# A hybrid attention and SSM decoder layer on one Trainium2 core: SSM stage, output projection and feed-forward in one block

## The chip, the cores and the metric

The kernel runs on one core of one Trainium2 chip. The metric is the device time in microseconds of one execution. The engines are called PE (TensorE), DVE (VectorE), ACT (ScalarE), POOL (GpSimd) and SP (SyncE, which issues DMAs here). Each has its own instruction stream and works through it in order; they meet through semaphores.

## What is computed

One layer over 1032 tokens together: 1024 of a prompt and 8 single new tokens of a sample group. `NSA` is an attention with compressed, selected and window branches, `ssm` a diagonal complex state-space scan over 32 groups of 16 channels. The change touches what follows the attention:

```python
y_ssm, h_re, h_im = ssm_scan(u, None, None, p)
x = x + jnp.concatenate([o_nsa, ssm_glu(y_ssm, p)], axis=-1) @ p['w_out']
x, conv_state = ffn_block(x, conv_hist, p)

def ssm_glu(y, p):
    z = jax.nn.gelu(y) @ p['w_glu'] + p['b_glu']
    za, zb = jnp.split(z, 2, axis=-1)
    return za * jax.nn.sigmoid(zb)
```

`w_glu` is 512 x 1024, `w_out` 1024 x 1024, the feed-forward has 2 x 2816 columns up and 2816 rows down. All is float32.

## The kernel before

Activations lie transposed: 128 channels on the partitions, 1032 tokens along the free dimension, so 1024 channels are 8 blocks. A matmul takes 344 tokens (`TG`), and three of them cover the tokens. Every float32 product of the later stages is made of three: both operands are split into a rounded upper part (ACT or POOL rounds by a copy) and a remainder (DVE or POOL subtracts), and upper x upper, upper x remainder and remainder x upper are added up in PSUM. One output block of the projection is thus 8 x 3 x 3 = 72 matmuls.

The kernel is a row of stages, each a `nc.Block()` with one program for each engine. All engines meet at the end of a block. The stages around the change:

- `stage_turn_attention` (L1773) turns the attention's result into `mixT` blocks 0 to 3.
- `stage_ssm` (L1839). SP loads the small tables, the Toeplitz blocks `TZ` and `x`, and later `w_glu`. PE makes the scan's inputs (L1937), DVE runs the scan (L2106 to L2126), PE makes y in eight banks (L1966 to L1991; the semaphore `y_ready` counts the batches of banks that are done), ACT applies gelu, PE turns y, and ACT and DVE split it into `g_up` and `g_rest`. Then comes the gated unit (GLU): for each of four output blocks b, PE makes the gate half (z = 1, banks 4 to 6) and the value half (z = 0, banks 0 to 2), 36 matmuls each (L2015). ACT takes the sigmoid of the gate (L2079, semaphore `sigm`), and DVE multiplies into `mixT` block 4 + b (L2158, `glu_out`). Between sigmoid 0 and 1 ACT copies out the end states and issues four stores (L2083 to L2089). PE may start gate b when sigmoid b - 1 is done, and value b when product b - 1 is done.
- `stage_ffn` (L2290) begins with the projection (`WOut`, L2176). SP loads `w_out` in four quarters of 256 columns (L2199) and then the first up-projection weights (L2348). ACT rounds the eight mix blocks into `mix_low` and `mix_high` (L2230) with the first two weight blocks between (L2228). DVE subtracts (`mix_rest`, L2259), POOL makes the weights' remainder (L2246). PE then runs eight products of 72 matmuls (L2214), in banks 0 to 2 for even and 4 to 6 for odd d, into which DVE adds x (L2264); `wo_split` holds two blocks. After that come the mean square, its root on ACT (L253), the scaling, and the loop of 22 steps of the feed-forward.

Memory is laid out by hand: `at(name, shape, type, offset)` puts a tile at an offset of each partition, and tiles of different stages share addresses.

## Time and profile before

| | us |
|---|---|
| median of 3 runs | 1873.81 (1873.04 to 1878.04) |
| the profiled execution, its time | 1878.63 |
| its span, first to last instruction | 1876.9 |
| PE busy | 1733.2 (92%) |
| DVE busy | 934.7 (50%) |
| ACT busy | 564.2 (30%) |
| POOL busy | 343.2 (18%) |
| mean granted clock of PE, as a share of 2.4 GHz | 0.954 |

The span is shorter than the time by the 1.7 us that lie around it. Busy shares are means over stages with different limits; what a change in one place is worth must be read from the waits of that place. The granted clock has two levels, 1.00 (2.4 GHz) and 0.50 (1.2 GHz); a mean between them says how much of a stretch was spent at either. PE's instructions overlap, so a busy PE is not PE at its peak.

### The profile page before, as it was taken

To read this page: it belongs to the slowest core of one execution; us is meant where nothing else is said; L and a number is where in the kernel's file an instruction comes from. 1 tells how busy PE (TensorE), PEld (TensorE's weight loads), DVE (VectorE), ACT (ScalarE), POOL (GpSimd) and SP (SyncE) were. 2 spreads that over 40 slices of the span, in tenths; PEclk is the share of its full clock that TensorE was granted. 3 is DMA by queue.
4 is the path that set the end of the run, shared out by engine and by line. 5 is a ranking of instruction groups with operands and counts; after the bars stand their busy time and mean duration, and the time that the engine had idled before them with its cause. 6 is when DMAs were issued, how large, how long until landed. Compare 5 with 4: busy or idle time off the path is not lost. (4 is left out here: it accounts for less than half of the span.)

```text
span 1876.9 us, 27213 instructions
## 1 busy us (share of the span) xinstructions
PE 1733.2 (92%) x10864; PEld 1493.9 (80%) x10864; DVE 934.7 (50%) x1591; ACT 564.2 (30%) x874; POOL 343.2 (18%) x288
## 2 busy tenths in 40 slices
PE   5999999948989999877979899999999999999988
PEld 4655889935556555457979899999999999999978
DVE  3356216756553545218231446555655565556544
ACT  4001115634543444311132233222222232222232
POOL 0000100031213121211125022212222222122210
PEclk8999999959999999887989899999999999999988
DMA  6312516411325235355040111211212112112102
GB/s 247 62 62 76 221 47 231 153 56 46 102 79 180 71 102 187 99 177 155 4 127 1 42 34 34 67 34 35 65 34 62 39 34 67 34 37 63 34 12 96
DMA packets 90957, 155.16 MB, mean 83 GB/s; under 512 B 15574, under 2 KB 68350, under 8 KB 88526
## 3 DMA queue, kind: packets, MB, share of 16 engines
q1 hardware_dynamic: 77008, 93.13, 15.4%
q0 software_dynamic: 13056, 59.77, 9.5%
q10 hardware_dynamic: 816, 1.18, 0.2%
q8 instruction: 54, 0.88, 0.2%
q14 instruction: 23, 0.19, 0.0%
HBM read 133.61 MB, written 24.83 MB: 84 GB/s over the span
## 5 line engine op out<-in xcount | busy, mean ns | idle before, releaser
L2396 PE MATMUL ps<-h_up,w_split 128*128 128x344 f32 x2112 | 399.6, 321 | 7.5 <-DVE h_rest L2558 5.7
L2568 DVE TENSOR_TENSOR xT<-ps,xT 128x688 f32<-128x688 f32 x352 | 228.4, 691 | 290.6 <-PE ps L2396 275.5
L2396 PEld LDWEIGHTS ps<-h_up,w_split 128*128 128x128 f32 x2112 | 345.4, 189 | 9.0 <-issue 3.6
L2396 PE MATMUL ps<-gated,wd_split 128*128 128x344 f32 x1584 | 260.2, 322 | 0.9 <-ACT last_row L2510 0.9
L2396 PEld LDWEIGHTS ps<-gated,wd_split 128*128 128x128 f32 x1584 | 252.9, 189 | 1.6 <-issue 1.1
L2396 PE MATMUL ps<-h_rest,w_split 128*128 128x344 f32 x1056 | 225.1, 321 | 0.4 <-ACT wd_split L2506 0.4
L2396 PEld LDWEIGHTS ps<-h_rest,w_split 128*128 128x128 f32 x1056 | 179.4, 189 | 0.7 <-ACT wd_split L2506 0.7
L2576 DVE SCALAR_TENSOR_TENSOR cv<-hu,ccol,cv 128x1024 f32<-128x1024 f32 x88 | 143.3, 1628 | 16.5 <-ACT cv L2484 10.7
L2482 ACT ACTIVATE hu<-ps 128x1032 f32<-128x1032 f32 x44 | 45.4, 1033 | 322.6 <-PE ps L2396 322.6
L2522 POOL TENSOR_TENSOR w_split<-w_raw,w_split 128x1024 fp32r<-128x1024 f32 x44 | 106.2, 2413 | 145.7 <-ACT w_split L2468 145.7
L1662 DVE TENSOR_REDUCE top<-ps 128x1 f32<-128x384 f32 (+4 forms) x124 | 71.3, 586 | 119.3 <-PE ps L1287 63.5
L478 PE MATMUL ps<-w_kvg,mixT 128*128 128x396 f32 (+1 forms) x288 | 96.8, 496 | 0.0
L1575 POOL DMA_INDIRECT unit<-in_cache_kv_sel,rows x64 | 60.4, 944 | 187.7 <-PE ps L1386 97.8
L1287 PE MATMUL ps<-kT,q_up 128*128 128x128 f32 (+3 forms) x336 | 73.5, 308 | 15.8 <-DVE kc L1639 11.2
L1287 PEld LDWEIGHTS ps<-kT,q_up 128*128 128x128 f32 x336 | 62.3, 203 | 31.1 <-issue 12.5
L2543 POOL TENSOR_TENSOR wd_split<-wd_raw,wd_split 128x1024 fp32r<-128x1024 f32 x22 | 54.9, 2496 | 166.1 <-ACT wd_split L2506 166.1
L478 PEld LDWEIGHTS ps<-w_kvg,mixT 128*128 128x128 f32 (+1 forms) x288 | 51.0, 179 | 42.9 <-issue 7.8
L1320 PE MATMUL ps<-q_up,kT 128*128 128x512 f32 x132 | 69.3, 525 | 12.5 <-POOL q L1592 9.9
L896 PE MATMUL ps<-rowsT,w_c 128*128 128x128 f32 (+1 forms) x576 | 76.2, 276 | 1.6 <-ACT rowsT L965 1.3
L896 PEld LDWEIGHTS ps<-rowsT,w_c 128*128 128x128 f32 x576 | 69.8, 192 | 3.4 <-issue 3.4
L945 DVE COPY rowsT<-ps 64x256 f32<-64x256 f32 (+1 forms) x144 | 59.4, 413 | 21.9 <-PE ps L887 19.9
L484 PE MATMUL ps<-w_qu,mixT 128*128 128x256 f32 (+1 forms) x288 | 70.1, 404 | 0.0
(457 smaller groups left out, 2556.8 us busy)
## 6 DMA issues: line engine op xcount, KB each, us to landing
w_raw<-in_w_up SPq DMA_DIRECT2D x44, 512.0 KB, 5.7
wd_raw<-in_w_down SPq DMA_DIRECT2D x22, 512.0 KB, 3.5
unit<-in_cache_kv_win POOLq DMA_DIRECT2D x16, 512.0 KB, 4.6
x_kept<-xT SPq DMA_DIRECT2D x1, 4128.0 KB, 24.6
xT<-x_kept SPq DMA_DIRECT2D x1, 4128.0 KB
xtok<-in_x_prompt SPq DMA_DIRECT2D x2, 2048.0 KB, 8.0
w_qu<-in_w_in SPq DMA_DIRECT2D x2, 2048.0 KB, 8.6
w_out_sb<-in_w_out SPq DMA_DIRECT2D x4, 1024.0 KB, 11.1
```

The costliest lines, as they stand in the source:

```text
L478: mm = pe.matmul(k.ps[0:n, bank + c, 0:KVH], hT[:, a, t * P:t * P + n], k.w_kvg[:, a, c * KVH:(c + 1) * KVH], **on)
L484: mm = pe.matmul(k.ps[0:n, bank + c, 0:256], tokens, k.w_qu[:, a, c * 256:c * 256 + 256], **on)
L896: mm = pe.matmul(k.ps[:, 4 + 2 * (j % 2) + h, x * P:x * P + n], k.w_c[:, x, 2 * quad + a].rearrange("p r e -> p (r e)"), k.rowsT[:, f % 4, ...
L945: ins = copy(k.rowsT[HD * s2:HD * s2 + HD, f % 4, h, :, 0:n], rows[:, s2, :, 0:n])
L1287: mm = pe.matmul(out, k.q_up[:, g % 2, h0 + h, :], k.kT[:, br, kvh, b0 * P:(b0 + nb) * P], start=True, stop=b0 not in masks)
L1320: pe.matmul(out, first, k.q_up[:, g % 2].rearrange("p h q -> p (h q)"), start=True, stop=False)
L1575: pool.indirect_dma_start(unit, None, pages, bass.IndirectOffsetOnAxis(ap=k.rows4[:, f, NH2 * n + bb:NH2 * n + bb + 1], axis=0)).then_inc( ...
L1662: dve.tensor_reduce(to, s, AX.X, ALU.max).then_inc(reduced, 1)
L2396: mm = pe.matmul(k.ps[:, bank + c, 0:TG], w(wn), x(xn)[:, c * TG:c * TG + TG], start=start and m == 0, stop=stop and m == 2)
L2522: pool.tensor_tensor(k.w_split[:, z, 1], k.w_raw[:, z], k.w_split[:, z, 0].bitcast(F32), ALU.subtract).then_inc(w_rest, 1)
L2568: dve.tensor_tensor(x[:, part], k.ps[:, bank + part.start:bank + part.stop, 0:TG], x[:, part], ALU.add).then_inc(added, 1)
L2576: dve.scalar_tensor_tensor(k.cv[:, z, 0:SEQ], k.hu[:, z, 1 - n:SEQ + 1 - n], w, k.cv[:, z, 0:SEQ], ALU.mult, ALU.add)
```

## The change

The stage of its own for the SSM goes. Its five programs become functions that the feed-forward's block calls first, so the engines no longer meet between the GLU and the projection; semaphores alone order them. In detail:

- SP asks for quarters 0 and 1 of `w_out` once all y banks are done, and for quarters 2 and 3 after the GLU, behind the first up-projection weights. `w_out_sb` holds two quarters instead of four (a ring); quarter q waits for the remainders of its predecessor's blocks.
- ACT rounds mix blocks 0 and 1 and weight block 0 between its end-state stores and sigmoid 1, and mix blocks 2 and 3 and weight block 1 before sigmoid 2. DVE subtracts the same mix blocks after GLU products 0 and 1. Blocks 4 to 7 follow after the GLU; `mix_high`, which holds their rounded parts, now lies where the GLU's weights were.
- Even products of the projection use banks 4 to 6, odd ones 0 to 2. Product 0 waits for the last sigmoid, product 1 for the last GLU product.
- On ACT, the copy of the convolution state (L2463) is now issued ahead of the SSM's work, and the load of the final norm's gain (L2464) behind the root of the mean square. ACT's wait for the end-state stores at the end of its SSM program goes; the end of the kernel waits for them as before.
- `sig` moves by 2 x 1032 floats. The work on each engine is otherwise the same, in the same order.

```diff
@@ ssm_programs, scalar @@
         for b in range(1, 4):
+            if b < 3:
+                w_out.round_mix(act, 2 * b - 2)
+                w_out.round_mix(act, 2 * b - 1)
+                w_out.round_weights(act, b - 1)
             sigmoid(b)
-            act.wait_ge(ssm_out, 64)
@@ ssm_programs, vector @@
         for b in range(4):
             dve.wait_ge(sigm, b + 1)
             dve.wait_ge(glu, b + 1)
             dve.scalar_tensor_tensor(k.mixT[:, 4 + b].rearrange("p (c t) -> p c t", c=3), k.ps[:, 0:3, 0:TG],
...
+            if b < 2:
+                w_out.rest_of_mix(dve, 2 * b)
+                w_out.rest_of_mix(dve, 2 * b + 1)
@@ plan_w_out @@
-    k.mix_low, o = at("mix_low", [P, KD // 2, TOK], F32R, k.off_u)
+    k.mix_high, _ = at("mix_high", [P, KD // 2, TOK], F32R, k.off_u)
-    k.w_out_sb, o = at("w_out_sb", [P, KD, D_MODEL], F32, k.off_wd)
+    k.w_out_sb, o = at("w_out_sb", [P, 2, KD, 2 * P], F32, k.off_kv + 4 * TOK * 4)
     k.wo_split, o = at("wo_split", [P, 2, 2, KD, P], F32R, o)
-    k.mix_high, o = at("mix_high", [P, KD // 2, TOK], F32R, o)
+    k.mix_low, o = at("mix_low", [P, KD // 2, TOK], F32R, o)
@@ WOut @@
+    def load(self, sp, q):
         k = self.k
+        if q >= 2:
+            sp.wait_ge(self.w_rest, 2 * q - 2)
+        sp.dma_start(k.w_out_sb[:, q % 2], k.dram["w_out"][0].rearrange("(a p) n -> p a n", p=P)[:, :, 2 * P * q:2 * P * (q + 1)]
+                     ).then_inc(self.w_in[q], 16)
+
+    def round_mix(self, act, a):
+        if a >= KD // 2:
+            act.wait_ge(self.k.glu_out, a - KD // 2 + 1)
+        if a == KD // 2:
+            act.wait_ge(self.k.glu_done, 4)
+        act.activation(self.mix_up(a), self.k.mixT[:, a], ACT.Copy).then_inc(self.m_upper, 1)
+
+    def rest_of_mix(self, dve, a):
+        dve.wait_ge(self.m_upper, a + 1)
+        dve.tensor_tensor(self.k.mix_rest[:, a], self.k.mixT[:, a], self.mix_up(a).bitcast(F32), ALU.subtract).then_inc(self.m_split, 1)
+
+    def round_weights(self, act, d):
+        act.wait_ge(self.w_in[d // 2], 16)
+        if d >= 2:
+
+            act.wait_ge(self.product, d - 1)
+        act.activation(self.k.wo_split[:, d % 2, 0], self.columns(d), ACT.Copy).then_inc(self.w_upper, 1)
+
+    def bank(self, d):
+        return 4 - 4 * (d % 2)
@@ WOut.tensor @@
             if d >= 2:
                 pe.wait_ge(self.added, d - 1)
+            elif d == 1:
+                pe.wait_ge(k.glu_out, 4)
+            else:
+                pe.wait_ge(k.sigm, 4)
@@ WOut.scalar @@
-        for a in range(KD):
-            act.activation(self.mix_up(a), k.mixT[:, a], ACT.Copy).then_inc(self.m_upper, 1)
-            if a in (1, 3):
-                upper(a // 2)
+        for a in range(KD // 2, KD):
+            self.round_mix(act, a)
@@ stage_ffn, sync @@
-            w_out.sync(sp)
+            ssm_sync(sp)
+            sp.wait_ge(k.y_ready, 4)
+            w_out.load(sp, 0)
+            w_out.load(sp, 1)
+            sp.wait_ge(k.glu_done, 4)
             load_up(0, 0, a_in)
             load_up(0, 1, g_in)
+            w_out.load(sp, 2)
+            w_out.load(sp, 3)
             sp.wait_ge(w_out.product, KD)
@@ stage_ffn, scalar @@
             act.dma_start(k.dram["s_ffn_conv"][0, :, 0], k.dram["state_ffn_conv"][0, :, 1]).then_inc(hist_out, 16)
-            act.dma_start(k.gain_row[:], k.dram["norm_final"].partition_broadcast(P)).then_inc(hist_out, 16)
...
+            ssm_scalar(act)
             w_out.scalar(act, lambda z: upper(0, z, (a_in, g_in)[z]))
+            act.dma_start(k.gain_row[:], k.dram["norm_final"].partition_broadcast(P)).then_inc(hist_out, 16)
```

## Rows read from the trace of the kernel before

**Rows 1.** The page, part 1: busy us, share of the span, instructions.

```profile
PE 1733.2 (92%) x10864; PEld 1493.9 (80%) x10864; DVE 934.7 (50%) x1591; ACT 564.2 (30%) x874; POOL 343.2 (18%) x288
```

**Rows 2.** Table of stretches: us, busy of each engine, PE clock, DMA share, GB/s.

```profile
core 0: us, PE busy (x) PEld busy (x) DVE busy (x) ACT busy (x) POOL busy (x), PEclk, DMA share, GB/s
...
943.20:954.50 11.30, 0.01 (x1) 0.04 (x1) 5.23 (x4) 5.61 (x6) 2.35 (x1) 0.66 0.77 260
954.50:960.50 6.00, 6.00 (x21) 6.00 (x22) 6.00 (x4) 4.13 (x5) 2.84 (x1) 0.50 1.10 346
960.50:968.80 8.30, 8.30 (x55) 8.30 (x54) 2.90 (x3) 0.00 (x0) 0.00 (x0) 1.00 0.46 114
968.80:1048.00 79.20, 79.20 (x506) 79.20 (x505) 8.63 (x7) 15.75 (x15) 33.43 (x14) 1.00 0.00 1
...
1064.70:1069.20 4.50, 4.49 (x16) 4.50 (x17) 4.50 (x5) 2.12 (x2) 0.00 (x0) 0.50 0.00 0
...
1106.60:1111.00 4.40, 4.40 (x18) 4.40 (x19) 1.13 (x2) 2.28 (x2) 0.19 (x1) 0.61 0.76 229
1150.00:1800.00 650.00, 650.00 (x4119) 649.93 (x4118) 380.62 (x497) 180.44 (x170) 145.21 (x95) 1.00 0.15 44
```

**Rows 3.** Waits, 843 to 1060: who waited for whom, us in total, times, longest.

```profile
PE ps L2214 <- POOL wo_split L2246: 11.4, 1, 11.4
...
ACT wo_split L2228 <- DMA w_out_sb<-in_w_out: 2.8, 1, 2.8
```

**Rows 4.** Timeline of DVE, 898 to 965: start, us, line, operation [idle before <-releaser].

```profile
931.88 1.29 DVE L2158 SCALAR_TENSOR_TENSOR mixT<-ps,vcol,sig 128x1032 f32<-128x1032 f32 x1 [10.05 <-PE ps L2015]
943.22 1.29 DVE L2158 SCALAR_TENSOR_TENSOR mixT<-ps,vcol,sig 128x1032 f32<-128x1032 f32 x1 [10.05 <-PE ps L2015]
947.21 2.38 DVE L2259 TENSOR_TENSOR mix_rest<-mixT,mix_low 128x1032 fp32r<-128x1032 f32 x2 [2.69 <-ACT mix_low L2230]
952.95 5.88 DVE L2259 TENSOR_TENSOR mix_rest<-mixT,mix_low 128x1032 fp32r<-128x1032 f32 x2 [3.35 <-ACT mix_low L2230]
958.75 4.65 DVE L2259 TENSOR_TENSOR mix_rest<-mixT,mix_high 128x1032 fp32r<-128x1032 f32 x4
```

**Rows 5.** Timeline of ACT and its DMA issues (ACTq), 898 to 965.

```profile
903.00 1.13 ACT L2079 ACTIVATE sig<-ps,vcol 128x1032 f32<-128x1032 f32 x1 [4.81 <-PE ps L2015]
...
909.39 0.36 ACT L2084 ACTIVATE ends<-ps 128x256 f32<-128x256 f32 x1
...
911.10 0.45 ACTq L2089 DMA_DIRECT2D out_s_ssm_im<-ends  x1
914.79 1.12 ACT L2079 ACTIVATE sig<-ps,vcol 128x1032 f32<-128x1032 f32 x1 [5.04 <-PE ps L2015]
...
946.12 2.02 ACT L2230 ACTIVATE mix_low<-mixT 128x1032 fp32r<-128x1032 f32 x2 [7.51 <-issue]
950.90 1.06 ACT L2228 ACTIVATE wo_split<-w_out_sb 128x1024 fp32r<-128x1024 f32 x1 [2.77 <-DMA w_out_sb<-in_w_out]
```

**Rows 6.** Timeline of POOL, 898 to 965.

```profile
952.04 2.35 POOL L2246 TENSOR_TENSOR wo_split<-w_out_sb,wo_split 128x1024 fp32r<-128x1024 f32 x1 [51.22 <-ACT wo_split L2228]
```

**Rows 7.** Timeline of SP's DMA issues (SPq), 898 to 965.

```profile
944.79 6.70 SPq L2199 DMA_DIRECT2D w_out_sb<-in_w_out  x4
```

**Rows 8.** The tile w_out_sb: its four loads, from issue to landing.

```profile
DMA to landing us min/median/max: 6.1/11.1/14.0
```

**Rows 9.** Timeline of DVE, 965 to 1090: the first output product taken up.

```profile
968.87 1.23 DVE L2264 TENSOR_TENSOR xT<-ps,xT 128x1032 f32<-128x1032 f32 x1 [5.47 <-PE ps L2214]
```

**Rows 10.** Timeline of PE, 825 to 898: state rows, last y batch.

```profile
836.26 0.69 PE L1928 MATMUL ps<-ident,hrow 128*128 128x128 f32 x2 [2.35 <-DMA hrow<-in_state_ssm_im]
...
883.33 3.84 PE L1991 MATMUL ps<-CW,H 64*128 64x128 f32 x64 [1.09 <-DVE H L2124]
```

**Rows 11.** Timeline of ACT, 965 to 1090: the root and what follows.

```profile
1053.29 0.21 ACT L253 ACTIVATE stat<-stat 128x9 f32<-128x9 f32 x1 [1.58 <-DVE stat L248]
1059.84 1.03 ACT L322 ACTIVATE factor_ffn<-ps 128x1032 f32<-128x1032 f32 x1 [6.34 <-PE ps L316]
```

More of the change, by code:

```diff
@@ new lines, in tensor, with open_bank, inputs @@
+        mm.then_inc(ys_ready, 1)
+        pe.wait_ge(tz_in, 16 * CH)
+        pe.wait_ge(s_read, 2)
+        pe.wait_ge(bus_read, 1)
+        def open_bank(bank):
+            pe.matmul(k.ps[:, bank, :], k.identb[:], k.mask_new[:, 0:1].broadcast_to([P, 512]), start=True, stop=False)
+        def inputs(g):
+            return pe.matmul(k.ps[:, 2 * (g // 8) + g % 2, g // 2 % 4 * P:g // 2 % 4 * P + P], k.uc[:, g, :], k.TZ[:, g, :],
+                             start=False, stop=False)
+        for bank in range(4):
+            open_bank(bank)
@@ L2256, in vector @@
         k = self.k
[L2257 to L2259 removed]
+        for a in range(KD // 2, KD):
+            self.rest_of_mix(dve, a)
         dve.wait_ge(k.x_back, 16)
```

499 lines of the change are left out of this document (238 added, 261 removed).

## The prediction

> **What bounds the kernel now.** I read four views in this order: the page's busy shares, the table of stretches around the change, the waits of those stretches, and the timelines of each engine across the hand-over. TensorE (PE) is busy 92% of the span, so the time is PE's work, PE's clock and PE's holes [rows 1]. In the feed-forward loop there is no hole at all: 650 us of 650, at full clock [rows 2]. The largest hole in the part that the diff touches stands between the gated unit (GLU) and the output projection. From 943.2 to 954.5 PE does nothing: 0.01 us busy in 11.3 us. Then it works for 6.0 us at a granted clock of 0.50, the lower level of 1.2 GHz, and only from 960.5 at 1.00, 2.4 GHz [rows 2]. The waits say who ended the hole: PE's first product waited 11.4 us for POOL's remainder of the first weights, and ahead of that ACT waited 2.8 us for the DMA of w_out [rows 3].
>
> The timelines give the chain inside the hole. DVE's last GLU product starts at 943.22 and takes 1.29 us [rows 4]; the stage ends, and only then is w_out asked for, at 944.79 [rows 7]. ACT rounds two mix blocks from 946.12, and rounds the first weights at 950.90, when they have come [rows 5]. POOL subtracts from 952.04 for 2.35 us [rows 6], which ends at 954.39, and PE starts. So the hole is not work that must stand there; it is w_out's load, rounding and remainder, none of which needs the GLU's result.
>
> **The change, part by part.**
>
> *What is removed.* The last GLU product is taken up by DVE at 943.22 [rows 4], the first output product at 968.87 [rows 9]: 25.65 us from one to the other. What PE has to do between is one product of 72 matmuls. Seven such products run in the steady stretch of 79.20 us [rows 2], so 11.31 us each; the GLU's pair of 72 takes 11.34 (from 931.88 to 943.22) [rows 4]. If PE goes from one into the other, 25.65 - 11.31 = 14.3 us leave the path. The other way round gives the same: the hole of 11.3 us, and half of the 6.0 us at half clock, 3.0 us [rows 2], together 14.3. The stage's end and start lie inside the hole and are not counted again.
>
> *Can the first product start at once?* It now uses banks 4 to 6, which the last sigmoid frees, and its first four blocks are the attention's half. Needed are therefore one quarter of w_out, two rounded and subtracted weight blocks, and blocks 0 to 3 of the mix, all during the GLU. SP asks for quarters 0 and 1 when the last y bank is done: that batch starts at 883.33 and takes 3.84 us, so 887.2 [rows 10]. Landing took up to 14.0 us when four quarters and more traffic were under way together [rows 8], so 901 at the latest. ACT then has, after sigmoid 0 (903.00) and the copies of the end states (909.39), four DMA issues, the last from 911.10 to 911.55 [rows 5]. Two roundings of the mix at 1.01 us and one of the weights at 1.06 us [rows 5] follow: 911.55 + 3.08 = 914.6. Sigmoid 1 began at 914.79 before [rows 5], so it is not late, or by some tenths; PE needs it only when it begins the third pair at 931.88 - 11.34 = 920.5, and the sigmoid takes 1.12 us, so 4.6 us are spare. The second portion, again 3.08 us, follows sigmoid 1 and is over by 919.0; the next sigmoid is due 11.3 us after the former. POOL does its two subtractions of 2.35 us [rows 6] by 917.0 and 921.4; it has no other work there. DVE's four subtractions stand between GLU products that are 11.34 us apart: the first two end at about 914.9, the others follow the product of 920.5 and end near 924.3, at 1.19 us each (2.38 for two; 4.65 for four later) [rows 4]. All of this costs nothing, since its cover is the GLU, 11.3 us a step, against 3.1 us on ACT, 2.4 on POOL and 2.4 on DVE. Without that cover it would cost the hole of before.
>
> *The half that stays behind.* Blocks 4 to 7 can only be rounded after the last GLU matmul, at 943.1, as their place held the GLU's weights. ACT has block 4 at 944.2. DVE does its last GLU product first, until 944.5, then block 4 until 945.7 and one more each 1.2 us: 946.9, 948.1, 949.3. PE reaches block 4 after 36 of 72 matmuls, 943.1 + 5.7 = 948.8, and the next ones 1.41 us apart, so block 7 at 953.0. The least slack is 3.0 us. Cost nothing; if it ran out, PE would stop briefly inside the product.
>
> *The later weights.* The rest of the projection keeps its order: ACT and POOL split block d+2 after product d. The ring of two adds two waits on SP. Quarter 2 is asked for after the GLU, behind 1 MB of w_raw; landing in 14 us at worst [rows 8], 957, and ACT wants it after product 3, at 943.1 + 34 = 977. Quarter 3 waits for the remainder of block 3, about 943.1 + 22.6 + 3.5 = 969, lands by 983, and is wanted after product 5, at 1000. Behind SP's wait nothing is queued that is due before product 8. Nothing.
>
> *The DMAs that are moved on ACT.* The copy of the convolution state, 176 KB, now goes out as the SSM stage starts, on ACT ahead of its first copy. PE waited there for the state rows by DMA (2.35 us, until 836.26) [rows 10], and that chain leads to everything in the stage, so a delay counts. No row shows this overlap. From below the cost is nothing, since ACT's own first copy ends long before PE goes on; a gain is excluded, as nothing is taken away there. From above it is the 176 KB read and written again at the 346 GB/s that the engines moved in a full stretch [rows 2], 2 x 0.5 = 1.0 us. I take 0.5. The broadcast of the final gain is moved behind the root: ACT is free from 1053.50 to 1059.84 [rows 11], an issue takes 0.45 (911.10 row) [rows 5]: nothing, with 5 us of cover.
>
> *Sum.* 14.3 - 0.5 = 13.8 us. The profiled execution took 1878.63 us, with a span of 1876.9 and 1.7 around it: 1864.8 by its own time, 1863.1 of span. It is the slowest of those shown, as their median is 1873.81, so the forecast against the median is **1860.0 us**.
>
> *What is late next.* Everything after the last product hangs on it by semaphores and moves as a whole. What need not repeat is the clock: PE ran 4.5 us at 0.50 from 1064.7 on and some of the 4.4 us from 1106.6 (mean 0.61) [rows 2], after short holes. At half clock these cost 2.2 and some 1.7 us. Either may come out shorter or longer once the preceding work stands elsewhere in time. So the likeliest case has a range of its own of 1857 to 1864.
>
> **A rule weighed against the trace.** DVE's subtractions of the mix took 2.38 us for two while POOL was idle, and 5.88 us for two while POOL subtracted weights (952.04) [rows 4, 6]; the longer one must have been over 3.4 us if the shorter kept its 1.2, and the clean price is back at 1.16 for each of the four from 958.75. The change puts more such pairs side by side, which speaks against it. The Trainium skill ("SBUF — State Buffer", section "Who interferes with whom") says that a DVE instruction with two SBUF inputs and a GpSimd instruction that reads SBUF exclude each other through a shared port, the first one holding it for its whole length. The trace agrees as far as it goes. By that rule the two subtractions between GLU steps would each wait at most one POOL subtraction of 2.35 us, which the 11.3 us of cover hides; the sum stays.
>
> **The rivals.**
>
> *A, contention at the hand-over.* If DVE's subtractions of blocks 4 to 7 ran at 3.4 us each, as the one beside POOL, they would end at 947.9, 951.3, 954.7 and 958.1. The last PE group of 9 matmuls would end at 958.1 + 1.4 = 959.5 instead of 954.4, some 5 us lost: **1865**. It is the rule above in the place where there is no cover. Against it: POOL's next subtraction waits for ACT's block 2, which waits for product 1, so POOL is idle from 921 to 955.
>
> *B, slower than before: ACT stands in front of its own sigmoid.* The wait for w_out's first quarter is now queued on ACT ahead of sigmoid 1, and PE waits for that sigmoid. It decides from the time at which the quarter lands: until 920.5 - 1.1 - 1.1 = 918.3 nothing is lost, 31 us after the request; from there each us is a us of the end, and the gain is used up at 45 us, the bound of measurement passed at 51 us. Landing at 52 us gives 1860.0 + 21 = **1881**. Against it: no load of this size took over 14.0 us [rows 8], and the DMA engines stood idle through the GLU. For it: only that SP may reach the request late, as it is in order.
>
> *C, the gain is given back.* Something bound to fixed time (x, the up-projection's weights, the history rows) could turn out to be the end of the wait at the start of the feed-forward: **1870 to 1874**. Against: the loads there are asked for by product 8 or earlier than before, and the steady loop has no slack that could swallow anything, as PE is never idle in it.
>
> *D, the hand-over keeps a hole* because the first product still needs something of the GLU. The banks say no: the last sigmoid is due half a pair, 5.7 us, before the GLU's end and takes 1.1. If a hole of 3 to 8 us stayed with a lower clock after it: **1865 to 1871**.
>
> **How the numbers follow.** Forecast 0.84, A 0.05, D 0.04, C 0.04, B 0.03. The runs of before lie between 1873.04 and 1878.04, so a median of the new kernel may also sit a few us off the sum. The range that should hold the time 8 times in 10 is 1856 to 1866: the likeliest case with its clock stretches and the spread of the runs, the unknown DMA cost of 0 to 1 us, and A. A measurement can tell 0.3%, 5.6 us, from no change. Faster by more than that: forecast, A, three quarters of D and a quarter of C, 0.93; within it: 0.04; slower: 0.03.
>
> **What would show each step.** In the profile of the changed kernel, DVE's first output product should be taken up 11.3 to 11.6 us after the last GLU product (25.65 before), at about 955; no row in which PE waits for POOL's wo_split; clock 1.00 from the GLU through the eight products; four roundings of mix_low and two of wo_split on ACT before 920, each sigmoid at its old distance; the quarters 0 and 1 landed by about 900; mix_rest of blocks 4 to 7 at 1.2 us each. The start of the SSM stage shows the DMA's cost as a later first bu matmul (0 to 1 us). I am wrong if PE stands over 1 us anywhere between the third sigmoid and product 1, if the GLU steps become longer than 11.4 us, or if the span after product 8 is not the old one within about 3 us.

## The result, and the profile of the kernel after

The changed kernel takes 1866.76 us (median of 20 runs, 1860.12 to 1874.44), the kernel before in the same comparison 1876.2 us (20 runs, 1871.54 to 1884.44). The ratio is 0.9952, with a 95% interval of 0.9942 to 0.9962. That is 9.4 us in the medians (8.9 in the means) where 13.8 were forecast. The time forecast, 1860.0, and its upper bound, 1866, are both too low. The base moved as well: the three runs that the forecast stood on had a median of 1873.81, the 20 have 1876.2. So 2.4 us of the miss of 6.8 are the base, and 4.4 are the size of the gain.

The page's busy times, as in [rows 1]:

```profile
PE 1734.5 (93%) x10863; PEld 1496.8 (80%) x10864; DVE 932.1 (50%) x1591; ACT 563.9 (30%) x874; POOL 344.1 (18%) x288
```

The work is the same, so what can have changed is PE's holes and its clock. The table of stretches (us, busy time of each engine, PE's granted clock, DMA share, GB/s) shows that the one in question is gone [rows 2]:

```profile
core 0: us, PE busy (x) PEld busy (x) DVE busy (x) ACT busy (x) POOL busy (x), PEclk, DMA share, GB/s
283.00:299.00 16.00, 16.00 (x88) 16.00 (x88) 4.74 (x15) 4.30 (x15) 0.97 (x1) 0.50 0.74 276
...
905.00:948.20 43.20, 43.20 (x277) 43.11 (x276) 11.68 (x14) 10.95 (x12) 6.10 (x3) 1.00 0.02 4
948.20:959.50 11.30, 11.30 (x74) 11.30 (x73) 5.86 (x5) 3.93 (x4) 0.00 (x0) 1.00 0.63 187
959.50:1038.80 79.30, 79.30 (x507) 79.30 (x505) 8.63 (x7) 15.73 (x15) 33.46 (x14) 1.00 0.04 14
```

PE runs from the GLU through all eight products without a gap, at 1.00. The timeline of DVE across the hand-over (start, us, line, operation, idle before it and its releaser), as in [rows 4, 9]:

```profile
925.52 1.29 DVE L2155 SCALAR_TENSOR_TENSOR mixT<-ps,vcol,sig 128x1032 f32<-128x1032 f32 x1 [5.45 <-PE ps L2012]
926.73 2.37 DVE L2214 TENSOR_TENSOR mix_rest<-mixT,mix_low 128x1032 fp32r<-128x1032 f32 x2
...
948.21 1.29 DVE L2155 SCALAR_TENSOR_TENSOR mixT<-ps,vcol,sig 128x1032 f32<-128x1032 f32 x1 [10.06 <-PE ps L2012]
949.42 4.65 DVE L2214 TENSOR_TENSOR mix_rest<-mixT,mix_high 128x1032 fp32r<-128x1032 f32 x4
959.55 1.23 DVE L2283 TENSOR_TENSOR xT<-ps,xT 128x1032 f32<-128x1032 f32 x1 [5.47 <-PE ps L2242]
```

From the last GLU product (948.21) to the first output product (959.55) it is 11.34 us; it was 25.65. This is the 14.3 us of the forecast. ACT's timeline, as in [rows 5]:

```profile
916.59 2.02 ACT L2210 ACTIVATE mix_low<-mixT 128x1032 fp32r<-128x1032 f32 x2 [1.86 <-issue]
918.52 1.04 ACT L2221 ACTIVATE wo_split<-w_out_sb 128x1024 fp32r<-128x1024 f32 x1
919.77 1.12 ACT L2074 ACTIVATE sig<-ps,vcol 128x1032 f32<-128x1032 f32 x1 [0.21 <-PE ps L2012]
```

The sigmoid at 919.77 waited 0.21 us for PE, not PE for it. POOL's two remainders start at 919.64 (2.69 us) and 923.83 (2.41 us), and w_out's quarters land in 4.8 to 8.3 us, where 14 had been allowed.

Where, then, is the rest? I cut both profiled executions at the same pieces of work. The span went from 1876.9 to 1865.3, so 11.6 us are to be shared out:

| from ... to | before | after | change |
|---|---|---|---|
| start to the copy of `mixT` ahead of the SSM | 827.66 | 832.37 | +4.7 |
| ... first operation of the scan | 18.87 | 19.34 | +0.5 |
| ... last GLU product | 96.69 | 96.50 | -0.2 |
| ... first output product | 25.65 | 11.34 | -14.3 |
| ... eighth output product | 79.21 | 79.27 | +0.1 |
| ... end | 828.8 | 826.5 | -2.3 |

The gain of the hand-over is there; 4.7 us of it are given away in the first row, where both programs are the same. Nearly all of that comes up in one place: from DVE's `kcp` memset (279.81 in before, 280.66 in after) to its first `kcs` operation (305.30 and 310.65) before needs 25.5 us and after 30.0. In the profiled execution of after PE was granted 0.50, the level of 1.2 GHz, from 283 to 299, busy all the time (first row of the table of stretches); just ahead of it, at 281.9, PE had stood 1.28 us for ACT. The kernel before in the same stretch:

```profile
283.00:299.00 16.00, 14.72 (x139) 14.37 (x139) 10.16 (x32) 7.86 (x23) 0.97 (x1) 1.00 0.73 281
```

At 1.00 the engine gets through 139 matmul records where at 0.50 there are 88. Is this chance, or does it come with the program? And is it all? One pair of traces can't say.

### The profile page after: what moved, and what is told of

Its sections match the earlier page's. It is cut to its first block and busy times, and to the rows that moved or that the text cites. A ratio compares the mean times of both kernels' runs of the same rounds, so it can differ in the third digit from the quotient of the medians.

```text
span 1865.3 us, 27202 instructions
## 1 busy us (share of the span) xinstructions
PE 1734.5 (93%) x10863; PEld 1496.8 (80%) x10864; DVE 932.1 (50%) x1591; ACT 563.9 (30%) x874; POOL 344.1 (18%) x288
## 5 line engine op out<-in xcount | busy, mean ns | idle before, releaser
L2607 DVE SCALAR_TENSOR_TENSOR cv<-hu,ccol,cv 128x1024 f32<-128x1024 f32 x88 | 142.5, 1619 | 16.4 <-ACT cv L2513 10.7
L1287 PE MATMUL ps<-kT,q_up 128*128 128x128 f32 (+3 forms) x336 | 74.4, 312 | 15.2 <-DVE kc L1639 10.6
L896 PE MATMUL ps<-rowsT,w_c 128*128 128x128 f32 (+1 forms) x576 | 82.5, 291 | 1.4 <-ACT rowsT L965 1.3
L1320 PE MATMUL ps<-q_up,kT 128*128 128x512 f32 x132 | 70.5, 534 | 12.4 <-POOL q L1592 9.9
L896 PEld LDWEIGHTS ps<-rowsT,w_c 128*128 128x128 f32 x576 | 76.2, 207 | 3.0 <-issue 3.0
```

Of the source, the lines that this page charges most:

```text
L896: mm = pe.matmul(k.ps[:, 4 + 2 * (j % 2) + h, x * P:x * P + n], k.w_c[:, x, 2 * quad + a].rearrange("p r e -> p (r e)"), k.rowsT[:, f % 4, ...
L1287: mm = pe.matmul(out, k.q_up[:, g % 2, h0 + h, :], k.kT[:, br, kvh, b0 * P:(b0 + nb) * P], start=True, stop=b0 not in masks)
L1320: pe.matmul(out, first, k.q_up[:, g % 2].rearrange("p h q -> p (h q)"), start=True, stop=False)
L2607: dve.scalar_tensor_tensor(k.cv[:, z, 0:SEQ], k.hu[:, z, 1 - n:SEQ + 1 - n], w, k.cv[:, z, 0:SEQ], ALU.mult, ALU.add)
```

## The experiments

Theory 1, that of the forecast: the merged hand-over is worth 14.3 us, and the copy of the convolution state at the start of the SSM stage costs 0 to 1. Rivals: (2) the moved copy costs more than that; (3) the gain is given back behind the hand-over (rival C of the prediction); (4) it is the clock of single executions, and means over more runs come out at 13.8. All differences of means below are to the kernel before on the same chip; a range in brackets is the ratio's 95% interval, and a ± stands for the 95% interval of a difference between two kernels on one chip. Different rows were in part run on different chips.

**The changed kernel again** (no edit):

> The changed kernel once more. Its first trace lost nothing at the hand-over (11.34 us from the last GLU product to the first output product, 25.65 before), while the times moved by some 9 us and not 13.8. Theory 1: the moved copy of the convolution state delays the start of the SSM stage, by 0.3 us in that trace but by 4 to 5 us in the mean: then this trace shows the first use of the scan inputs (DVE L2103) well over 19.3 us after the first mixT copy (L1796; 18.9 before). Theory 2: the stages that the change does not touch differ from execution to execution by some us through the stretches of low clock, and the true gain is the local 14 us or near it: then the local numbers repeat within 0.3 us, while the start of the first mixT copy moves by several us (827.7 and 832.4 in the two traces so far), and the ratio to before comes out at 0.9925. Theory 3: the hand-over has a hole in other executions: more than 11.6 us between the two products here.

> The changed kernel, for comparison in this group. Theory 1: ratio 0.9945 to 0.9955, as the copy takes 4 to 5 of the 14 us. Theory 2: 0.992 to 0.9935. Both expect 11.34 us between the last GLU product and the first output product, and 3.2 us of idle time at L1925.

> The changed kernel again, on the chip of the next kernel. In all three profiles of it so far PE has a low-clock stretch near 283 us, so that the first copy of mixT comes at 831.5 to 832.4 us instead of 825 to 828.5, and from there to the first output product it is 127.2 to 127.9 us, against 125.0 to 125.3 with the copy not ahead of the state rows. If the low stretch belongs to the execution: it can be absent here (first copy by 828), and the profiled run would then be at 1863. If it belongs to this program: present again, 831.5 to 832.4. Either way 127.2 to 128.1 us to the first output product, and a mean 8.5 to 10.5 us below the kernel before.

Measured: 6 runs, -10.3 us (0.9932 [0.9912, 0.9953]); 12 runs, -9.3 us (0.995 [0.9934, 0.9966]); 6 runs, -9.1 us (0.9949 [0.9934, 0.9964]). With the first comparison that is -9.2 us over 44 runs. Each trace has 11.34 us at the hand-over, and each has the low clock near 283 (0.50, 0.57, 0.58 and 0.50 from 283 to 299). The last of them:

```profile
283.00:299.00 16.00, 16.00 (x88) 16.00 (x87) 4.69 (x14) 4.49 (x15) 0.97 (x1) 0.50 0.75 283
```

So repeated runs don't come out at 13.8.

**The hand-over alone undone, in the merged program.** The early load and the splits during the GLU go back behind it:

```diff
-            if b < 3:
-                w_out.round_mix(act, 2 * b - 2)
-                w_out.round_mix(act, 2 * b - 1)
-                w_out.round_weights(act, b - 1)
             sigmoid(b)
+        act.wait_ge(glu, 4)
+        for b in range(1, 3): ...the same three lines...
...
-            sp.wait_ge(k.y_ready, 4)
+            sp.wait_ge(k.glu_done, 4)
             w_out.load(sp, 0)
             w_out.load(sp, 1)
```

> The changed kernel with its early work undone: w_out's quarters 0 and 1 are asked for after the GLU, and all eight mix blocks and both weight blocks are rounded after it. The programs stay joined. If the 14.3 us come from the early work alone: a hole of about 9 to 11 us (one block boundary less than the 11.3 of before), the lower clock after it for about 6 us, and a time 1 to 3 us under before, ratio 0.9985 to 1.000. If joining the programs is worth much by itself: a hole under 6 us and a ratio near 0.997.

Measured: 12 runs, +2.0 us (1.0008 [0.9991, 1.0025]), where 1 to 3 us less than before had been expected. ACT waits for the load and DVE's subtractions lengthen beside POOL, as in the kernel before (lines of ACT, then DVE):

```profile
950.24 1.06 ACT L2219 ACTIVATE wo_split<-w_out_sb 128x1024 fp32r<-128x1024 f32 x1 [2.87 <-DMA w_out_sb<-in_w_out]
```

```profile
945.42 1.29 DVE L2156 SCALAR_TENSOR_TENSOR mixT<-ps,vcol,sig 128x1032 f32<-128x1032 f32 x1 [10.05 <-PE ps L2012]
952.28 5.87 DVE L2212 TENSOR_TENSOR mix_rest<-mixT,mix_low 128x1032 fp32r<-128x1032 f32 x2 [3.28 <-ACT mix_low L2208]
968.06 1.23 DVE L2281 TENSOR_TENSOR xT<-ps,xT 128x1032 f32<-128x1032 f32 x1 [5.34 <-PE ps L2240]
```

The hand-over is 22.64 us here, 3.0 less than in before, because quarters 0 and 1 alone are asked for first; and yet the kernel is 2.0 us over before. The early load with the splits is worth 2.0 + 9.2 = 11.2 us in the mean (12.3 ± 3.6 against the changed kernel on the same chip), and 22.64 - 11.34 = 11.3 in the trace. So, as closely as the runs can say, the hand-over's gain arrives at the end, and (3) falls: nor is the stretch behind the products longer (826.5 us against 828.8). What is left of the change cost 3.0 + 2.0 = 5.0 us in these runs.

**The copy moved behind the root**, beside the gain's load:

```diff
-            act.dma_start(k.dram["s_ffn_conv"][0, :, 0], ...).then_inc(hist_out, 16)
...
             w_out.scalar(act, lambda z: upper(0, z, (a_in, g_in)[z]))
+            act.dma_start(k.dram["s_ffn_conv"][0, :, 0], ...).then_inc(hist_out, 16)
             act.dma_start(k.gain_row[:], ...).then_inc(hist_out, 16)
```

> The changed kernel, with the copy of the convolution state issued behind the root of the mean square, beside the gain's load, and not ahead of the SSM. Theory 1 (the copy at the SSM's start costs 4 to 5 us): 1862, ratio 0.9925, that is 4 to 5 us less than r_after. Theory 2 (it costs the 0.3 us of the trace): within 1 us of r_after in its comparison, and 0.3 us less from the first mixT copy to the last GLU product (115.84 in the changed kernel, 115.56 before).

> e_conv_late once more, the changed kernel with the copy behind the root. It was 5 us under r_after in one comparison whose intervals just touch (0.9904 and 0.9932). Theory 1: again 4 to 6 us under r_after2, ratio to before 0.990 to 0.992. Theory 2: 0 to 1.5 us under r_after2, ratio 0.992 to 0.994.

Measured: -16.5 us (0.9904 [0.9886, 0.9923]) and -15.2 us (0.9923 [0.9901, 0.9944]), 6 runs each, medians 1861.87 and 1862.73. The changed kernel ran on the same chips at -10.3 and -9.3, so one DMA put elsewhere gave 6.2 (± 3.5) and 6.0 (± 2.7) us.

**The copy alone, in the kernel before**, put at the start of its SSM stage:

```diff
         def _(act):
+            act.dma_start(k.dram["s_ffn_conv"][0, :, 0], ...).then_inc(conv_copied, 16)
             act.wait_ge(us_turned, 1)
```

> The kernel before, with only the copy of the convolution state moved to the start of ACT's SSM program. Theory 1: 4 to 5 us slower than before, ratio 1.0025. Theory 2: 0.3 us slower, ratio 1.000 within its interval; the TZ loads go out over some 10.6 us and not 8.6, as in the changed kernel, which delays x and nothing else.

> e_conv_early once more, the kernel before with the copy at the start of the SSM: it was 4.5 us slower in the mean with four of twelve runs at 1887 and above. Theory 3: again 1 to 5 us slower, and if the profile falls in a slow execution its trace shows DVE's addition into H at over 4 us and PE idle ahead of the second y batch (L1988's line) by over 4 us. Theory 2: within 2 us of before.

Measured: +4.4 us over 12 runs (1.0024 [1.0007, 1.0042]) and +6.0 over 11 (1.0032 [1.0017, 1.0047]). From both sides it is 4.4 to 6.2 us, and (2) stands. What in it costs so much?

**Is it the bytes?** Three more copies of the same 176 KB, to scratch, behind the first:

```diff
+            for n in range(3):
+                act.dma_start(conv_scratch[n], k.dram["state_ffn_conv"][0, :, 1]).then_inc(more_out, 16)
```

> The changed kernel with three more copies of the same 176 KB behind the convolution state's, into scratch memory, all ahead of ACT's SSM program. Theory 1 (the copy's traffic at the start of the SSM is what costs 4 to 5 us): three more cost at least 8 us over r_after2, and the trace shows where: the state rows land later, PE's idle time ahead of L1925 (2.35 us before, 3.2 with one copy) rises to 5 us or more, or a later load, TZ or CW, is waited for. Theory 2 (the copy costs 0.3 to 1 us): 1 to 3 us, all of it at L1925. In both, ACT's three more issues of 0.8 us delay its first copy, at most by 1.5 us.

Measured: -12.9 us (0.9934 [0.9911, 0.9957]), 6 runs. Four copies cost no more than one, so the cost does not grow with the bytes. They even cost less: the changed kernel stands at -9.3 on the same chip, 3.6 (± 3.1) us worse. No theory here expected that, and it stays unexplained.

**Is it the place?** The same copy, issued on ACT just after the state `h0` has been taken from PSUM, that is behind the state rows:

```diff
         act.activation(k.h0[:]..., ACT.Copy).then_inc(h_kept, 1)
+        act.dma_start(k.dram["s_ffn_conv"][0, :, 0], ...).then_inc(k.hist_out, 16)
```

> The changed kernel with the copy issued on ACT right after h0 is copied, so behind the state rows and ahead of the scan. If the copy costs by delaying the rows: idle time at L1925 back to 2.3 us or less, and the time as e_conv_late, -15 to -16. If its traffic hurts later loads (CW, TZ, x) or PE's own work: rows early but the time as the changed kernel, -9 to -11.

> The copy of the convolution state just behind the copy of the state again. Its one profile so far has the low-clock stretch (first copy of mixT at 830.53) and its six runs are 16.4 us below the kernel before. Theory that the copy's place costs 2.7 us by the stretch from mixT to the first output product and that the early clock stretch of about 4 us differs by execution: 125.0 to 125.4 us in that stretch, the low stretch present or not, and a mean 5 to 7 us below the changed kernel on this chip, as its executions have the low stretch less often. Rival, that both kernels have the low stretch always: only 2.7 us below the changed kernel. Rival, that nothing but chance separated the two: no difference beyond 1.5 us.

Measured: -16.4 us (0.9914 [0.9895, 0.9933]) and -12.5 us (0.9935 [0.992, 0.995]), 6 runs each, the latter on the chip on which the changed kernel had -9.1: 3.4 (± 2.3) us better, less than the 5 to 7 expected. So what costs is the place ahead of the state rows, though the four copies, in the same place, cost less. First PE's transposes of them, by kernel (start, us, and PE's idle time before, with the releaser). In after, with the copy:

```profile
841.84 0.69 PE L1925 MATMUL ps<-ident,hrow 128*128 128x128 f32 x2 [3.20 <-DMA hrow<-in_state_ssm_im]
```

with the copy behind the root:

```profile
833.87 0.44 PE L1925 MATMUL ps<-ident,hrow 128*128 128x128 f32 x2 [2.26 <-DMA hrow<-in_state_ssm_im]
```

and with the copy just behind the state:

```profile
837.94 0.44 PE L1925 MATMUL ps<-ident,hrow 128*128 128x128 f32 x2 [1.95 <-DMA hrow<-in_state_ssm_im]
```

and in its second profile:

```profile
835.79 0.69 PE L1925 MATMUL ps<-ident,hrow 128*128 128x128 f32 x2 [1.89 <-DMA hrow<-in_state_ssm_im]
```

The wait is 1.88 to 2.48 us in the eight profiles with nothing ahead of the rows, 3.20 to 3.88 in the nine with one copy, and 4.11 with four. Direct delay: 1.4 us in the mean. SP also needs 0.74 us to issue the second load of the rows, against 0.42. That is over the upper end of the forecast, and still a small part of what the means show.

The lines show a second cost. The two transposes take 0.69 us where PE's granted clock is 0.50, and 0.44 where it is 1.00. In the second case the scan starts 17.2 us after the first copy of `mixT` in the mean (16.9 to 17.5); at 0.50 it is 18.8 us with the rows early (18.6 to 18.9), and 19.8 with the rows late (19.1 to 21.1). All twelve profiles with late rows have 0.50 there, and three of the eight with early rows: before, before with POOL's wait (below), and the one just shown. So the longer wait itself is some 1.0 us, and the clock that goes with it another 1.5, which before's own profile pays as well.

**A late row without any copy.** On the version with the copy behind the root, the load of `K0` is issued ahead of the rows:

```diff
+        sp.dma_start(k.K0[:], kk[:, :, 0:GC]).then_inc(k0_in, 16)
         for n, h in enumerate((k.dram["state_ssm_re"], k.dram["state_ssm_im"])):
             sp.dma_start(k.hrow[:, n], ...).then_inc(h_in, 16)
-        sp.dma_start(k.K0[:], kk[:, :, 0:GC]).then_inc(k0_in, 16)
```

> e_conv_late with the load of K0 issued ahead of the two state rows, so that the rows come about 0.7 to 1.2 us later with no copy there. If a delay of the rows by itself costs the 5 to 6 us (through what clock PE has in the scan and when POOL meets DVE): -10 to -12. If a delay costs what it is: -14.5 to -15.5.

Measured: -10.3 us (0.9948 [0.993, 0.9966]), 7 runs, against -15.9 over the 12 without the edit on other chips, and -16.4 with the copy just behind the state on the same one (6.0 ± 3.5 us). In its trace PE waits 2.67 us, and its transposes take 0.69 us. A few tenths of a microsecond at the rows went with 5 us at the end, with no copy in sight. So I looked for something that goes by which of two pieces of work comes first.

**The collision.** The profile of the second kernel with the early copy in before shows it. The lines of DVE and of POOL at the scan's tail:

```profile
848.20 2.29 DVE L2109 TENSOR_TENSOR tt<-E,ps 128x2048 f32<-128x2048 f32 x1 [15.82 <-PE ps L1939]
...
877.42 2.29 DVE L2124 TENSOR_TENSOR decay<-E,tt 128x2048 f32<-128x2048 f32 x1
879.62 3.12 DVE L2126 TENSOR_TENSOR half<-E,tt 128x2048 f32<-128x2048 f32 x1
882.78 4.31 DVE L2127 TENSOR_TENSOR H<-decay,half 128x2048 f32<-128x2048 f32 x1
```

```profile
878.91 1.69 POOL L2039 CAST w_glu_up<-w_glu_sb 128x1024 fp32r<-128x1024 f32 x1 [39.75 <-PE ps L1971]
880.68 4.26 POOL L2041 TENSOR_TENSOR w_glu_rest<-w_glu_sb,w_glu_up 128x1024 fp32r<-128x1024 f32 x1
```

and what PE does then:

```profile
887.15 5.47 PE L1993 MATMUL ps<-CW,H 64*128 64x128 f32 x64 [4.60 <-DVE H L2127]
```

The same lines of after (DVE, POOL, PE):

```profile
851.71 2.29 DVE L2103 TENSOR_TENSOR tt<-E,ps 128x2048 f32<-128x2048 f32 x1 [14.31 <-PE ps L1934]
...
883.14 2.28 DVE L2120 TENSOR_TENSOR half<-E,tt 128x2048 f32<-128x2048 f32 x1
885.46 3.01 DVE L2121 TENSOR_TENSOR H<-decay,half 128x2048 f32<-128x2048 f32 x1
```

```profile
883.91 2.40 POOL L2033 CAST w_glu_up<-w_glu_sb 128x1024 fp32r<-128x1024 f32 x1 [39.73 <-PE ps L1966]
886.40 4.27 POOL L2035 TENSOR_TENSOR w_glu_rest<-w_glu_sb,w_glu_up 128x1024 fp32r<-128x1024 f32 x1
```

```profile
888.52 3.84 PE L1988 MATMUL ps<-CW,H 64*128 64x128 f32 x64 [0.97 <-DVE H L2121]
```

Alone, the DVE operations take 2.29 us each, the cast 1.04 and POOL's subtraction 2.35. Every lengthened one ends, to within 0.2 us, where it would if each waited until the other engine's was over. In after: DVE's half ends at 885.42; the cast, taken up at 883.91, ends at 886.31, 0.9 after that; H ends at 888.47, 2.2 after the cast; the subtraction ends at 890.67, 2.2 after H. In the other kernel the cast begins 0.8 us before the end of `decay` (879.71) and ends at 880.60; half ends at 882.74, 2.1 later; the subtraction gets in before H and ends at 884.94, 2.2 later; H ends at 887.09, 2.2 later. So H waits for the cast alone (short case) or for the cast and then the subtraction (long case). The Trainium skill ("SBUF — State Buffer", section "Who interferes with whom") calls the port pair that both engines use an exclusive lock, and by that rule each of these times comes out.

The border between the cases is the end of `decay`, 31.5 us after the scan's start in every profile. POOL's cast is not tied to the scan: it starts when PE has read the last inputs (39.7 us of idle before it). It began at 32.20 in after, and between 31.67 and 33.32 in the other short cases. It began at 30.71 in the kernel above and at 30.80 in the merged kernel with the late hand-over, the two long ones. H then ends 38.89 after the scan's start instead of 36.75, PE stands 4.60 us instead of 0.97, and the batch that follows takes 5.47 us instead of 3.84. The last GLU product is 100.6 us behind the scan's start, instead of 96.5 in after: 4.1 us for an order that hangs on less than a microsecond.

**The collision taken away.** POOL waits for H before the first cast:

```diff
         pool.wait_ge(tz_done, 1)
+        pool.wait_ge(h_made, 2)
         for b in range(4):
```

First on the changed kernel:

> The changed kernel, copy at the start, with the one wait of e_pool_waits: POOL splits w_glu only after the scan's second result. So far the changed kernel stands at -9 us in 38 runs and the one with the late copy at -16 in 12, while the traces show the copy costing 1 to 2 us at the state rows (L1925); four copies cost no more than one. Theory 3: the rest of the 6 us is a long case in some executions, as in the trace of e_load_split_late, where POOL's split of w_glu and DVE's last two scan operations keep each other waiting (4.5 us there). Then this kernel has no run above 1871 and a mean of -13 to -14. Theory 4: that collision has nothing to do with the copy's cost: still -9 to -10, with single runs above 1873.

DVE and POOL there:

```profile
881.05 2.29 DVE L2121 TENSOR_TENSOR half<-E,tt 128x2048 f32<-128x2048 f32 x1
883.37 2.29 DVE L2122 TENSOR_TENSOR H<-decay,half 128x2048 f32<-128x2048 f32 x1
```

```profile
885.83 1.04 POOL L2034 CAST w_glu_up<-w_glu_sb 128x1024 fp32r<-128x1024 f32 x1 [45.55 <-DVE H L2122]
886.95 2.36 POOL L2036 TENSOR_TENSOR w_glu_rest<-w_glu_sb,w_glu_up 128x1024 fp32r<-128x1024 f32 x1
```

All four are back at their own durations, with PE still waiting 3.62 us for the rows behind the copy, and DVE's H ends 36.0 us after the scan's start. Then the same wait on the version with the copy behind the root, on that with the late rows, on before with the early copy, on before alone, and on the version with the copy just behind the state:

> e_conv_late with one more wait: POOL begins to split w_glu only when DVE has finished the scan's second result (h_made at 2), not as soon as PE has read the inputs. In the traces so far POOL's first subtraction took 4.27 us and the later ones 2.35, and DVE's addition into H beside it 3.01 us against 2.29, in e_load_split_late even 4.31, with 4.5 us of idle time on PE and the lower clock after it. If the two engines keep each other waiting there: DVE's addition takes 2.29 in this trace, POOL's cast 1.04 and subtraction 2.4, the distance from the first scan operation to the last GLU product falls from 96.5 to about 95.8, and the time is 0.7 us less than e_conv_late2 where that had the short case and 4 to 5 where it had the long one, 1 to 3 in the mean. If that overlap is free: no change, or a us more for POOL's later start, as the GLU waits for its weights.

> e_rows_late (-10.4 us in the mean) with POOL's wait for the scan's second result. If the collision is what a late row costs: -14 to -16, no run over 1871, DVE's addition into H at 2.29 us. If it is something else, such as PE's clock: -9 to -12.

> e_conv_early (+4.5 and +5.9 us in the mean of two groups) with the same wait. If the collision is the cause: -1 to +1.5, since the row's delay of about 1 us stays and the short case's 0.7 goes, and no run over 1885. If not: +4 to +6.

> The kernel before with the same wait alone. Its own trace showed the short case. If before is hit seldom: 0 to -1.5 us. If it is hit in a fifth or more of its executions, which would fit its runs of 1884 to 1887: -1.5 to -3, with a narrower spread.

> The changed kernel with the copy behind the state rows and POOL's wait: the version that the findings point to. -15.5 to -17.5 us, ratio 0.991 to 0.992, no run above 1868. If the wait has a cost of its own, POOL's first weights coming late for the GLU: -13 to -15.

| version | rows | without POOL's wait | with it | difference |
|---|---|---|---|---|
| after | late | -9.2 (44 runs) | -15.1 (6) [0.9904, 0.9936] | -5.9 |
| copy behind the root, K0 first | late | -10.3 (7) | -13.9 (6) [0.991, 0.9948] | -3.6 |
| before, copy early | late | +5.2 (23) | -0.6 (12) [0.9981, 1.0017] | -5.8 |
| before | early | 0 | -2.4 (12) [0.9976, 1.0003] | -2.4 |
| copy behind the root | early | -15.9 (12) | -13.4 (6) [0.9912, 0.9957] | +2.5 |
| copy just behind the state | early | -14.5 (12) | -12.4 (6) [0.9927, 0.9967] | +2.1 |

Where the rows are late, the wait goes with 3.6 to 5.9 us less; in merged programs with early rows, with 2.1 to 2.5 us more. Only the -5.9 and the -5.8 are clear of the noise, some 2 and 4 us to either side, and both compare runs on different chips. The others are not; on one chip the difference of the fifth row is 1.8 ± 3.1 us. The four copies, late rows as well, stand at -12.9 without the wait, so late rows alone do not fix the time. Both repairs together were expected to be best (-15.5 to -17.5) and were not (-12.4, 1867.01 us). The four lowest medians are those of one repair, the copy behind the root (1861.87, 1862.73) or just behind the state (1863.34, 1863.32).

**Do the traces bear this out?** Every profiled execution, cut at the first copy of `mixT` (DVE) and the first output product; "low" is a granted clock of 0.50 to 0.59 in the stretch from 283 to 299, in the others it was 1.00:

| kernels | to `mixT` | `mixT` to first output product |
|---|---|---|
| after, four profiles | 832.37, 831.53, 832.04, 832.24 (all low) | 127.18, 127.91, 127.81, 127.27 |
| copy behind the root, two | 826.32, 828.46 | 125.14, 125.19 |
| copy just behind the state, two | 830.53 (low), 827.68 | 125.33, 126.72 |
| four copies | 826.34 | 128.10 |
| K0 first | 829.74 (low) | 127.05 |
| after with POOL's wait | 828.56 | 127.55 |
| K0 first with POOL's wait | 831.34 (low) | 128.40 |
| early rows with POOL's wait, two | 825.39, 827.07 | 125.00, 124.53 |
| before | 827.66 | 141.21 |
| before with the copy early, two | 823.71, 828.04 | 141.94, 147.25 (long case) |
| the same with POOL's wait | 827.95 | 141.22 |
| before with POOL's wait | 829.61 (low) | 139.29 |
| merged, hand-over undone | 825.02 | 143.04 (long case) |

Three things come out. First, in the stretch that the change touches, the copy ahead of the rows costs 2.0 us: after's mean is 127.5, that of the four profiles without copy or POOL wait 125.6. The four are not alike, though: three lie at 125.1 to 125.3, with PE's clock at 1.00 at the transposes, and the one at 126.72 had 0.50 there. In the programs of before the same place costs 0.7 us in the short case (141.94 against 141.21), where both have 0.50, and 1.9 with POOL's wait. Second, the long case costs 4.2 to 5.3 us when it comes (147.25 against 141.94; 143.04 less the 11.3 of the hand-over is 131.7 against 127.5). It came in two of the nine profiles with late rows and free POOL, and in none of after's four. Third, the early low clock goes with 4.3 us: the eight profiles that have it come to `mixT` at 831.2 in the mean, the twelve others at 826.9. It was there in 4 of 4 profiles of after and in 4 of 16 of all the others. Two of the twelve have a shorter one a little later (0.64 from 299 to 305 in the second profile with the copy behind the root, 0.79 in after with POOL's wait), and are among the latest of them, 828.46 and 828.56. The kernel with the copy just behind the state had it once and once not, so it is not fixed by the program alone. POOL's wait on the changed kernel left the touched stretch as long as it was (127.55): that execution is shorter by its head, 828.56 instead of 832. So the wait's 5.9 us on after can't be put down to the collision. Nor does a long batch by itself mean one: K0 first with POOL's wait has DVE's and POOL's operations at their own durations, and yet PE stands 1.88 us ahead of H and takes 5.47 us for the batch.

## Why the prediction was wrong, point by point

- **The hand-over, 14.3 us: right.** 25.65 became 11.34, and undoing it costs 11.2 us in the mean (12.3 ± 3.6 on one chip) where the traces say 11.3. No row shows PE waiting for POOL's `wo_split`, and the clock is 1.00 through the eight products.
- **The work during the GLU at no cost: right.** Roundings done at 919.6, sigmoid 0.21 us after its matmul, POOL's first remainder 2.69 us and the second 2.41 for 2.35; the quarters landed in at most 8.3 us of the 14 allowed. DVE's pair took 2.38 and 2.37.
- **Blocks 4 to 7: right.** 4.65 us for four, the first taken up at 949.42, with PE never idle. Rival A, and B and D with it, did not happen.
- **The later weights: right.** 79.27 us for the seven products against 79.21.
- **The DMAs that are moved on ACT: wrong.** This is the term that failed. It was 0.5, with 0 and 1.0 as its ends. It measures 3.4, 6.0 and 6.2 us in the means of the three chips on which the copy was moved, and 4.4 and 6.0 where it was put into before. The traces show less: 2.0 us against the merged kernels without it (127.5 against 125.6 from `mixT` to the first output product), and 0.6 against before's own profile (127.5 + 14.3 - 141.2), which has PE's clock at 0.50 ahead of the scan as well. I asked how long the bytes take, 2 x 0.5 us at the full rate. The runs say that the size does not matter (-12.9 with four copies). What matters is that the loads behind the copy land later, that PE stands 3.2 to 3.9 us instead of 1.9 to 2.5 for them, and that its clock is at 0.50 when it goes on, where it can be 1.00 with the rows early, 1.5 us up to the scan. The shift can also let POOL's subtraction in ahead of DVE's last addition, some 4 us more, but none of after's four profiles has that case. How the means come to 3.4 to 6.2 is not shown. "That chain leads to everything in the stage, so a delay counts" took it to count once.
- **What need not repeat is the clock: right, but looked for in the wrong places.** I listed the two low stretches behind the projection. The one that told in the profiles is near 283 us, far ahead of the change, and before's profile does not have it. All four profiles of after do, for some 4.3 us. Whether it tells in the means too is open (below). From `mixT` to the first output product after is 141.2 - 127.5 = 13.7 us shorter, where the sum said 13.8, and the means give 9.2. That the sum came out in its own stretch is partly luck: moving the copy gives 2.0 us there, not 0.5, and merging without it wins 1.3 us more than the hand-over (141.2 - 125.6 - 14.3), which no step had. These lie between `mixT` and the scan, 18.87 us in before and 17.6 in the mean of the four profiles without the copy, three of which have PE's clock at 1.00 at the transposes.
- **The rule weighed against the trace: the rule holds, and was weighed in the wrong place.** I priced DVE beside POOL at the mix's subtractions, which have 11.3 us of cover. I left out the pair that stood without cover already, POOL's split of `w_glu` beside the scan's tail, since the diff doesn't touch it. But a delay on the path to the scan moves one of the two against the other. In after's four profiles this did not decide: they have the short case, as before's has. The reading of the 5.88 us was loose too: with one subtraction at 1.2 the other would be 4.7. The longest of that line is 3.42, which leaves 2.46 for the other, so both were held.
- **Rival C** had nearly the size, 1870 to 1874 against a base of 1873.81, but not the reason: nothing was given back behind the hand-over.
- **The gain's load: right.** It goes out at 1044.03, and the stretch behind the products is not longer (826.5 us against 828.8).
- **The range** took the unknown cost from the bytes alone and the three runs' median as if it were exact; with 20 runs it is 2.4 us higher.

**Open.** Whether the low clock near 283 comes with the changed program or by chance. It starts ahead of every instruction that the edits move, and one kernel had it in one profile and not in the next, which speaks for the execution; 4 of 4 against 4 of 16 speaks for the program. The mean granted clock of every execution helps a little, as it is known for those without a trace too: the four profiled executions of after have 0.952 to 0.954, its 40 others 0.957 in the mean, and only 6 of them 0.954 or less. So it is not likely that all runs of after have what its profiles have. It is not excluded either, as one profile with the copy just behind the state has the stretch at a mean clock of 0.958.

The same clocks bear on what the copy costs in the means. They are 0.9568 over the 44 runs of after and 0.9596 over the 12 with the copy behind the root; 0.9547 over 91 runs of before and 0.9526 over 23 with the copy early in it. Such gaps are 10 and 8 us more at the lower level, worth up to 5 and 4 us if PE worked all through them (an estimate from these clocks). So much of the 3.4 to 6.2 us can be clock, of which the traces show 1.5 us at the scan; where the rest is lost is not shown. Open as well: how often the long case comes in the runs without a trace; why POOL's wait gives 5.9 us on after, where the traces show nothing of it in the stage; why it costs some 2 us where the rows are early; and why the copy early in before kept runs at 1884 and 1887 with the wait in place.

## What to carry to other kernels

Price a moved DMA not by its bytes but by who lands behind it: look for a small load on the path that is issued in the next microseconds, and put the copy behind it, which here cost one line and gave 3 to 6 us. Look as well at the clock at which PE goes on after the wait: a longer hole can cost more than its length. Where DVE operations on the path stand beside POOL work that something else releases, the time can have two values, as here, and less than a microsecond chooses between them. And cut the traces at the same pieces of work, ahead of the change too, with several profiles of each kernel: a clock stretch elsewhere can be worth half of the effect, as here, and one profile can't tell it from the change.

## What the runs showed of the hardware that was not expected

- A DRAM-to-DRAM copy of 176 KB lengthens the wait for small loads issued within the next microsecond from 1.9-2.5 to 3.2-3.9 us; four of them only to 4.11. After's issues show the order, first ACT's queue, then SP's:

```profile
837.67 0.79 ACTq L2491 DMA_DIRECT2D out_s_ffn_conv<-in_state_ffn_conv  x1
```

```profile
838.51 0.74 SPq L1907 DMA_DIRECT2D hrow<-in_state_ssm_im  x1
```

- At the scan's tail DVE and POOL held each other up for whole instructions, in turns: 2.29 became 3.01, 3.12 and 4.31 us, 1.04 became 1.69 and 2.40, 2.35 became 4.27. Even a small DVE copy with one input was held: 32 columns took 2.22 us in after beside POOL's subtraction, and 0.19 in the kernel above.

```profile
888.50 2.22 DVE L2123 COPY ends<-H 128x32 f32<-128x32 f32 x1
```

- Near 283 PE was granted 0.50 for some 13 to 16 us, busy all the while, in some executions, and 1.00 in others of programs that are identical up to there. All twenty profiles have the same wait of 1.28 to 1.29 us for ACT just ahead of it. It goes with 4.3 us at the end of the stage.
- After the wait for the state rows PE went on at 0.50 in all twelve profiles with late rows, and at 1.00 in five of the eight with early rows. The first is 0.69 us for the two transposes, the second 0.44.
